# Block order on the up side of a gated feed-forward stage, with the transposes one block later and a copy ahead of a ring wait

### What is the reference?

```python
def swiglu(h, w_in, w_out):
    gu = h @ w_in                       # 2048 x (2 * 5504)
    g, u = jnp.split(gu, 2, axis=-1)
    return (jax.nn.silu(g) * u) @ w_out
```

### Which lines change?

The copy `t2` moves ahead of the wait for a free ring slot. From pair 1 on the up side runs ordinary, shared, ordinary, shared, ordinary, corner (before: ordinary, corner, shared, ordinary, shared, ordinary); the stop flags of the accumulation follow. The transposes go ahead of the third sub-block of the next gate side instead of the second. Work and data moved stay the same.

```diff
@@ pair_slots
-        up = [(STD, 1), (CORNER, 0), (STD, 2), (STD, 3)]
+        up = [(STD, 1), (STD, 2), (STD, 3), (CORNER, 0)]
     if i + 1 in FAST_PAIRS:
-        up = up[:2] + [(SHARED, 0), up[2], (SHARED, 1), up[3]]
+        up = up[:1] + [(SHARED, 0), up[1], (SHARED, 1)] + up[2:] if i else \
+            up[:2] + [(SHARED, 0), up[2], (SHARED, 1), up[3]]
@@ TensorE, side
+                    last_std = max(j for j in range(n) if slots[j // 2][0] == STD)
+                    last_of = [n - 1, last_std]
...
-                                               j == t == 0, j == n - 1 and t == 1)
+                                               j == t == 0, j in (last_std, n - 1) and t == 1 and j >= last_of[m])
...
-                            mm = block(banks[0], from_comb(3, half), s, 0, CW, False, False)
+                            mm = block(banks[0], from_comb(3, half), s, 0, CW, False, j == n - 1)
@@ TensorE, gate_up
-                        side(i, GATE_AT[i], gate, gate_bank, None, {1: lambda: turn_last(i)})
+                        side(i, GATE_AT[i], gate, gate_bank, None, {2: lambda: turn_last(i)})
@@ ScalarE, ffn_split
-                act.wait_ge(multiplied, s - 3)
                 if kind == SHARED and half == 1:
                     nc.scalar.activation(t2[:, arg, :], raw[:, g % 4, 3, :], ACT.Copy)
+                act.wait_ge(multiplied, s - 3)
```

### What did one profiled run look like?

How to read it: one execution, slowest core, us unless ns; L and a number is a source line. 1 busy time by engine, 2 the same in 40 slices (tenths; PEclk the granted TensorE clock), 3 DMA queues, 4 the chain that set the end, 5 groups by cost and what they waited for, 6 DMA issues and landing times.

```text
span 2057.9 us, 23760 instructions
## 1 busy us (share of the span) xinstructions
PE 2029.7 (99%) x9326; PEld 1675.2 (81%) x9326; DVE 1331.6 (65%) x1470; ACT 1046.1 (51%) x1342; POOL 24.7 (1%) x34
## 2 busy tenths in 40 slices
PE   8999999999999999999999999999999999999998
PEld 6888888888888878888888888878888888888886
DVE  6788877756555574456655665588877886555554
ACT  6555555545444454445555544465555554444443
POOL 0000000000000000000100000000000000000000
PEclk9999999999999999999999999999999999999999
DMA  6666666756555645555554455456565666565553
GB/s 237 206 219 201 191 208 196 234 163 221 187 178 200 209 160 187 181 185 163 164 163 145 166 197 210 164 184 202 192 209 195 205 219 210 159 228 196 187 189 125
DMA packets 199175, 392.71 MB, mean 191 GB/s; under 512 B 7409, under 2 KB 15778, under 8 KB 198562
## 3 DMA queue, kind: packets, MB, share of 16 engines
q1 hardware_dynamic: 198610, 388.16, 57.2%
q10 hardware_dynamic: 464, 3.15, 0.4%
HBM read 389.19 MB, written 2.10 MB: 190 GB/s over the span
## 4 chain that ended last, share of the span: by engine, by line
PE 94%; DVE 3%; ACT 2%; DMA 1%; issue 1%; POOL 0%; DVEq 0%; ACTq 0%
PE acc L510 17%; PE acc L512 16%; PE acc L511 16%; PE acc L594 10%; PE acc L596 10%; PE acc L595 10%; PE tp L594 3%; PE tp L596 3%; PE tp L595 3%; PE tp L537 2%; DVE w_lo L1189 1%; PE tp L765 1%; DMA gain<-in_ffn_norm_post 1%; PE tp L739 1%; DVE w_lo L1156 1%; ACT w_hi L874 1%
## 5 line engine op out<-in xcount | busy, mean ns | idle before, releaser
L1156 DVE TENSOR_TENSOR w_lo<-raw,w_hi 128x1024 fp32r<-128x1024 f32 x408 | 497.1, 1225 | 455.9 <-ACT w_hi L852 438.8
L852 ACT ACTIVATE w_hi<-raw 128x1024 fp32r<-128x1024 f32 x408 | 428.9, 1058 | 441.9 <-PE acc L512 437.8
L1189 DVE TENSOR_TENSOR w_lo<-raw,w_hi 128x1024 fp32r<-128x1024 f32 (+1 forms) x400 | 467.3, 1180 | 184.2 <-ACT w_hi L874 182.3
L874 ACT ACTIVATE w_hi<-raw 128x1024 fp32r<-128x1024 f32 (+1 forms) x400 | 404.6, 1023 | 340.0 <-PE acc L596 240.8
L594 PE MATMUL acc<-w_hi,h_hi 128*128 128x512 f32 (+1 forms) x928 | 356.5, 384 | 0.7 <-DVE w_lo L1189 0.5
L596 PE MATMUL acc<-w_hi,h_lo 128*128 128x512 f32 (+1 forms) x928 | 354.3, 382 | 0.0
L595 PE MATMUL acc<-w_lo,h_hi 128*128 128x512 f32 (+1 forms) x928 | 354.2, 382 | 0.0
L510 PE MATMUL acc<-w_hi,h_hi 128*128 128x512 f32 x736 | 293.9, 399 | 8.7 <-DVE w_lo L1156 6.5
L512 PE MATMUL acc<-w_hi,h_lo 128*128 128x512 f32 x736 | 287.7, 391 | 0.0
L511 PE MATMUL acc<-w_lo,h_hi 128*128 128x512 f32 x736 | 287.0, 390 | 0.0
L510 PE MATMUL acc<-w_hi,a_hi 128*128 128x512 f32 x688 | 268.2, 390 | 1.9 <-DVE w_lo L1156 1.9
(11 more groups left out here) (146 smaller groups left out, 1742.3 us busy)
## 6 DMA issues: line engine op xcount, KB each, us to landing
raw<-in_ffn_w_in SPq DMA_DIRECT2D x126, 1024.0 KB, 5.0
raw<-in_w_in SPq DMA_DIRECT2D x68, 1024.0 KB, 5.2
raw<-in_ffn_w_out SPq DMA_DIRECT2D x56, 1024.0 KB, 5.1
raw<-in_ffn_w_in SPq DMA_DIRECT2D x68, 512.0 KB, 4.0
raw<-in_ffn_w_out SPq DMA_DIRECT2D x40, 768.0 KB, 4.3
raw<-in_w_out SPq DMA_DIRECT2D x16, 1024.0 KB, 5.1
raw<-in_ffn_w_in SPq DMA_DIRECT2D x16, 768.0 KB, 4.4
raw<-in_ffn_w_in SPq DMA_DIRECT2D x32, 256.0 KB, 4.2
```

Of the source, the lines that this page charges most:

```text
L852: nc.scalar.activation(w_hi[:, s % 4], raw[:, g % 4, s % 2 * 2:s % 2 * 2 + 2], ACT.Copy)\
L874: nc.scalar.activation(w_hi[:, s % 4, 0:n], raw[:, g % 4, s % 2 * 2:s % 2 * 2 + n], ACT.Copy)\
L1156: nc.vector.tensor_tensor(w_lo[:, s % 4], raw[:, g % 4, s % 2 * 2:s % 2 * 2 + 2], w_hi[:, s % 4].bitcast(F32), ALU.subtract).then_inc(lo_r ...
L1189: nc.vector.tensor_tensor(w_lo[:, s % 4, 0:n], raw[:, g % 4, s % 2 * 2:s % 2 * 2 + n], w_hi[:, s % 4, 0:n].bitcast(F32), ALU.subtract).the ...
```

### What were the times without the change?

| | |
|---|---|
| time, median of 3 runs | 2059.66 us (2059.2 to 2059.77) |
| the profiled execution: time, span | 2059.54 us, 2057.9 us |
| granted TensorE clock (mean) | 0.999 |
| busy: TensorE, VectorE, ScalarE | 2029.7 us (99%), 1331.6 us (65%), 1046.1 us (51%) |
| feed-forward matmuls, L594 to L596 (gate and up) | 928 each, 382 to 384 ns in the record |
| start to start of two matmuls in an undisturbed stretch | 0.23 us |
| ScalarE rounding, L874, 128x1024 | 1058 ns |

### Did it help?

New time over old: 0.9947, so faster.

The changed kernel takes 2048.53 us in the median of six runs (2047.69 to 2049.08), against 2059.72 us for the kernel before on the same chip: 11.2 us less, ratio 0.9947, 95% interval 0.9936 to 0.9957.

A forecast was written before the change was run, and what follows sets the result against it. The prediction took TensorE to bound the kernel; -7.4 us for the stop, +2.8 us and -0.6 us at the transposes summed to -5.2 us, giving 2054.4 us, range 2048 to 2061.

The forecast's parts named there:

- The prediction's term for it, 7.4 us: First shared half behind two corners: TensorE's wait of 0.53 us goes in all fourteen pairs with corner and shared blocks, -7.4 us.
- the lead of three sub-blocks: Shared slot: short corner and shared sub-blocks use up the lead of three; ordinary blocks between them remove the 0.53 us wait.
- the term for the transposes: Next gate side: transposes wait 0.5 us, not 0.3, +2.8 us over fourteen pairs; last fast pair of each stage, -0.6 us.
- The old wait: TensorE ahead of the transposes before the change: products ended at T + 3.0, transposes due at T + 2.7, 0.3 us.
- The rival, that VectorE falls further behind at every transpose: VectorE falls another 0.7 us behind at every transpose and keeps it: +5 us, 2065 us; chance of slower 0.13.

### Why was the prediction right and wrong?

**The direction and the range held.** Forecast was 2054.4 us (2048 to 2061); measured were 2048.53 us, half a microsecond inside the lower end. The forecast gain was 5.2 us, the measured one 11.2 us.

**The main cause is the stop of TensorE in the second half of the first shared slot, fourteen times about 0.55 us.** There ScalarE did a block-sum copy (0.63 us) between getting the free ring slot and rounding the weights into it, so that the low part came late. With that copy alone moved ahead of the wait, the kernel took 2051.56 us in place of 2059.41, and the step into that half fell from 0.66 to 0.24 us. With the copy left in its place and only the order and the transposes changed, it took 2048.51 us, without that stop as well. So in the change as made, the copy and the order each remove the stop, and their gains must not be added. The prediction's term for it, 7.4 us, was right in size: the copy alone brought 7.85 us.

**The prediction gave the order the removal of the stop; this is half right.** It said that short sub-blocks use up the lead of three sub-blocks and that the copy comes on top. The old order with the copy ahead has no stop, so the short sub-blocks alone did not use up the lead; only with the copy behind the wait did they.

**The step that failed is the term for the transposes.** It was forecast that they would wait 0.5 us in place of 0.3, a loss of 2.2 us in all; they gained about 2.1 us. The mechanism was right: with the corner slots last, VectorE's chain to `stage` ends later, and with the transposes left in their old place the kernel took 2110.88 us, TensorE waiting 2.6 us ahead of them in fourteen pairs. Its size was off by half a microsecond. The prediction let VectorE's first low part end 1.2 us after the side and added the durations of the records behind it, a cross sum of 0.68, a low part of 1.23, two fixes of 1.29 and two products of 1.49 us: 5.9 us. But VectorE's records overlap: from start to start the trace of the changed kernel shows 1.14 us for the first low part, then 0.60, 1.14 and 1.19 us, and 1.40 us for the two products, 5.47 us from a start 0.06 us ahead of the side's end. The Trainium skill, page "Perfetto Trace Analysis", section "Optimizing Scalar/DVE Operations", says that part of a profiled latency overlaps with the next instruction. The trace agrees: each of the first four of these records overlaps the next by 0.08 to 0.09 us. In all, the products end 5.4 us after the side, TensorE arrives at the same time, and the wait is 0.02 us and not 0.5. The 1.2 us itself came out right (283.49 - 282.32 = 1.17 us), though it does not follow from the prediction's own figures: rounding of 1.06 and a low part of 1.23 us from 1.36 us ahead of the end would be done 0.9 us after it; the rounding began later, 1.16 us ahead of the end. The old wait was over-rated too: 0.37 - 0.23 = 0.14 us, not 0.3; but where there was a stop, the step behind the transposes was longer too (0.85 us, against 0.79 us in the old order with the copy ahead and the transposes later, which had no stop there).

**The sum, from the traces:** fourteen times 0.55 us for the stop make 7.7. From the matmul ahead of the transposes to the one behind them it took 1.22 us before; now it takes 1.10 us in the fourteen pairs and 1.03 us in the last fast pair of each stage: 14 x 0.12 + 2 x 0.19 = 2.1 us. Together this is 9.8 of the 10.4 us between the two spans. The 0.6 us left were not traced to one place; clean steps between matmuls average 0.227 us in both kernels, a few behind each stop 0.24.

**The rival, that VectorE falls further behind at every transpose, did not come about:** the step ahead of the transposes is 0.25 to 0.26 us in all fourteen pairs, without growth from pair to pair.

**The order itself was no gain.** The copy and the later transposes in the old order took 2048.13 us, the whole change 2048.53. The order makes the later transposes necessary (without them 62 us are lost) and takes a part of their gain back (1.10 us at each, against 1.02 us in the old order); it gives nothing that the copy doesn't give.

### What carries over to other kernels?

In a ring with several waits ahead of one operation, put every step that does not need the ring slot ahead of the wait for it: here one moved line was worth 7.85 of 11.2 us. When several small edits remove the same stop, measure each alone, since their gains do not add. In a chain on one engine, take the steps from start to start in the trace, not the durations of the records: over the five records of this chain the difference was almost half a microsecond, and decided whether TensorE waits.

### What was not expected of the hardware?

A stop of TensorE can cost more than its length, and stops of one length need not cost the same. In the kernel with the transposes in their old place, TensorE stood idle for 2.59 us ahead of the transposes in fourteen pairs and for 1.99 us in two. Behind twelve of these sixteen waits a slow stretch followed. In one of them the granted clock was 0.57 over 3.9 us, 1.00 before and after, and matmuls of 512 columns stepped at 0.43 us, which fits the lower level of 1.2 GHz, in place of 0.23 us. The Trainium skill, page "TensorE: Matmul & The Clock Gate", section "Part 1: The HAM clock gate", states a step of 426.7 ns for 512 columns at the lower level. The trace agrees, with its 0.43 us. Behind the other four waits the granted clock stayed at 1.00. A pair with the slow stretch took 47.5 us from transposes to transposes, one without it 45.9 us, and one of the changed kernel 43.2 us: of the 4.35 us lost in a slow pair, 1.61 came from the stretch and the rest from the wait. These runs do not show what decides whether the stretch follows. Behind the short stops of the kernel before (0.27 us in the wait rows) the steps stayed between 0.22 and 0.34 us, without such a stretch.
